# Hybrid attention and HGRN2 layer on eight cores: attention key blocks shifted by 64 positions

### Which function is being tuned?

```python
D_MODEL, BATCH, SEQ = 1024, 8, 4096
DILATED_PATTERNS = ((128, 1), (512, 4), (2048, 16))   # window, dilation
ATTN_BLOCK = 128
...
def _dilated_window_attn(q, k, v, window, dilation):
    ...
    scores = jnp.einsum('bhrnqe,bhrnke->bhrnqk', qb, kw) * (e ** -0.5)
    qi = jnp.arange(ATTN_BLOCK)[:, None]
    kj = jnp.arange(2 * ATTN_BLOCK)[None, :]
    dist = ATTN_BLOCK + qi - kj
    band = (dist >= 0) & (dist <= span)          # span = window // dilation = 128
    ...
    p = jnp.exp(scores - m[..., None])
    l = jnp.sum(p, axis=-1)
    o = jnp.einsum('bhrnqk,bhrnke->bhrnqe', p, vw)
...
    num = sum(wts[i][..., None] * outs[i][0] for i in range(len(outs)))
    den = sum(wts[i] * outs[i][2] for i in range(len(outs)))
...
    proj = hn @ w_in[layer]                      # 8 parts of 512 columns: 8 attention heads of 64, 4 HGRN2 heads of 128
    ...
    mixed = jnp.concatenate([y_attn, y_hgrn], axis=-1)
    x = x + mixed @ w_out[layer]
return _rmsnorm(x, final_norm_w)
```

### What does the change do?

The key blocks are shifted by 64 positions against the query blocks. The keys from 64 before a query block's start to 64 after it form one full block for its 128 queries (units "a", "A4", "A1"; in the first half of the sequence the dilation-16 units stay as they were). What is left of the band are two quarters of 64 keys and 64 queries: own keys 64 to 127 with the block's second 64 queries (LOW, on partitions 0 to 63), and the keys 128 to 65 before the start with its first 64 queries (HIGH, partitions 64 to 127). They form units "b" (dilation 16) and "B" (dilations 4 and 1 together). The quarters that are empty are not computed. The number of units falls from 184 to 144; score matmuls go from 936 to 2,008 and value matmuls from 1,176 to 2,008, of which 768 in each case have 128 columns and 1,240 have 64 columns and cover 64 of the 128 rows. The value tiles are loaded with the shift, their edges by loads of their own. Scores and values are issued one unit at a time and no longer two. GpSimd masks a, b and A4, VectorE B and A1.

```diff
     t = 4 * (q % 32) + q // 32
-    am = np.concatenate([(t >= k), (t <= k)], axis=1).astype(np.float32)
+    half = q[:, 0:64]
+    th = 4 * (half % 16) + half // 16
+    low = k < 64
+    am = np.concatenate([(k - 64 <= t) & (t <= k + 64)] + [np.where(low, k <= u, k - 64 >= u) for u in (half, th)], axis=1).astype(np.float32)
...
-            V4[i] = sb(f"V4_{i}", [128, 4, 5, 192], BF16)
-            V1[i] = sb(f"V1_{i}", [128, 17, 192], BF16)
+            V4[i] = sb(f"V4_{i}", [128, 4, 6, 192], BF16)
+            V1[i] = sb(f"V1_{i}", [128, 18, 192], BF16)
...
-        msk1 = sb("msk1", [128, 2, 4, 128], BF16)
+        mskA = sb("mskA", [128, 2, 4, 128], BF16)
+        mskB = sb("mskB", [128, 2, 8, 64], BF16)
         Pa = [sb(f"Pa{i}", [128, 2, 512], BF16) for i in range(5)]
-        Pp4 = sb("Pp4", [128, 2, 512], BF16)
-        Pp1 = sb("Pp1", [128, 2, 128], BF16)
-        P4 = [sb(f"P4_{i}", [128, 2, 512], BF16) for i in range(6)]
-        P1 = [sb(f"P1_{i}", [128, 2, 512], BF16) for i in range(6)]
+        PA4 = [sb(f"PA4_{i}", [128, 2, 512], BF16) for i in range(3)]
+        PB = [sb(f"PB_{i}", [128, 2, 512], BF16) for i in range(3)]
+        PA1 = [sb(f"PA1_{i}", [128, 2, 512], BF16) for i in range(3)]
         accF = [sb(f"accF{i}", [128, 2, 512], F32) for i in range(2)]
...
         units = []
         for s in range(8):
             b, c = divmod(s, 4)
-            for n in range(4 if b == 0 else 8):
-                units.append((s, "a", n, 0))
-            if b:
-                units.append((s, "p4", 4, 0))
-                units.append((s, "p1", 4, 0))
+            for n in H4:
+                if b:
+                    units.append((s, "b", n))
+                units.append((s, "a", n))
             for st in range(4 * b, 4 * b + 4):
-                for kind in ("d4", "d1"):
-                    for k in range(2):
-                        units.append((s, kind, st, k))
+                for kind in ("A4", "B", "A1"):
+                    units.append((s, kind, st))
         NU = len(units)
-        at = {u: g for g, u in enumerate(units)}
         last_of = {u[0]: g for g, u in enumerate(units)}
-        last_a = {u[0]: g for g, u in enumerate(units) if u[1] == "a"}
+        last_a = {u[0]: g for g, u in enumerate(units) if u[1] in ("a", "b")}
         NSUM = 32
-
-        def keys(d, r, j):
-            s0 = r + d * 128 * j
-            return slice(s0, s0 + d * 127 + 1, d)
-
-
-        def queries(b, d, r, j, nb):
+        LOW, HIGH, ALL = slice(0, 64), slice(64, 128), slice(0, 128)
+
+        def keys(d, r, p0, count):
+            s0 = r + d * p0
+            return slice(s0, s0 + d * (count - 1) + 1, d)
...
+        def queries(d, r, j, half=None):
             if d == 16:
-                first, dims = 2048 * j + 128 * (r % 4) + r // 4, [[512, 4], [4, 32]]
-            elif d == 4:
-                first, dims = 512 * j + 128 * r, [[512, nb], [1, 128]]
-            else:
-                first, dims = 512 * (j // 4) + 32 * (j % 4), [[32 if j % 4 < 3 else 416, nb], [128, 4], [1, 32]]
-            return first - b * HB, [x for x in dims if x[1] > 1]
+                return 128 * (r % 4) + r // 4 + (1024 * half if half else 0), [[512, 4 if half is None else 2], [4, 32]]
+            if d == 4:
+                return 512 * (j % 4) + 128 * r + (64 * half if half else 0), [[1, 128 if half is None else 64]]
+            return 512 * (j % 16 // 4) + 32 * (j % 4) + (16 * half if half else 0), [[128, 4], [1, 32 if half is None else 16]]
+
+
+        def sums(d, r, j, half=None):
+            if d == 16:
+                return r // 4 + (256 * half if half else 0), [[128, 4 if half is None else 2], [4, 32]]
+            if d == 4:
+                return 128 * r + (64 * half if half else 0), [[1, 128 if half is None else 64]]
+            return 32 * (j % 4) + (16 * half if half else 0), [[128, 4], [1, 32 if half is None else 16]]
...
+        def blocks_of(g):
+            s, kind, n = units[g]
             b = s // 4
+            d16 = [(16, n + 4 * a, b) for a in H4]
+            d4 = [(4, r, n) for r in H4]
+            d1 = [(1, 0, 4 * n + j) for j in H4]
+            return {"a": d16, "b": d16, "A4": d4, "A1": d1, "B": d4 + d1}[kind]
+
+        def halves(g):
+            return units[g][1] in ("b", "B")
+
...
+        def parts_of(g):
+            for i, (d, r, j) in enumerate(blocks_of(g)):
+                if halves(g):
+                    res.append((d, r, j, LOW, 64 * i, 1))
+                    if j:
+                        res.append((d, r, j, HIGH, 64 * i, 0))
+                elif d == 16 and j == 0:
+                    res.append((d, r, j, ALL, 128 * i, None))
+                else:
+                    res.append((d, r, j, ALL if j else HIGH, 128 * i, None))
+        def first_key(d, j, rows, half):
+            if half == 1:
+                return 128 * j + 64
+            if half == 0:
+                return 128 * j - 128
+            if d == 16 and j == 0:
+                return 0
+            return 128 * j - 64 + rows.start
+
+
+        def value_tile(s, d, r, j, half):
+            b = s // 4
+            if d == 16:
+                return V16[:, r, 0 if half is None else 1, :]
+            at = 1 if half is None else 2 if half else 0
+            if d == 4:
+                return V4[s % 2][:, r, j - 4 * b + at, :]
+            return V1[s % 2][:, j - 16 * b + at, :]
+
...
+        half_unit, last_use = {}, {}
+        for g, (s, kind, n) in enumerate(units):
+            if kind == "A1" or kind == "a" and s >= 4:
+                half_unit[g] = g - 1
+            last_use[g] = g + 2 if halves(g) else g + 1
         prob_prev, seen = {}, {}
...
-        ADD_LAG, SQ_LAG, SUM_LAG, Y_LAG = LAG, LAG + 2, LAG + 4, LAG + 6
+        ADD_LAG, SQ_LAG, SUM_LAG, Y_LAG = LAG, LAG + 2, LAG + 3, LAG + 5
...
+        def v_rows(c, d, r, p0, blocks):
+            dims = [[768 * d, 128 if blocks else 64]] + ([[768 * d * 128, blocks]] if blocks else []) + [[1, 192]]
+            return bass.AP(v_t, 768 * (r + d * p0) + 192 * c, dims)
+        def v_edge(c, d, p0):
+            return bass.AP(v_t, 768 * d * p0 + 192 * c, [[768 * d, 64], [768, d], [1, 192]])
+            i = bass.AP(v_t, 768 * 16 * 64 * b + 192 * c, [[768 * 16, 128], [768, 16], [1, 192]])
+            e.dma_start(out=V16[:, :, 0, :], in_=i).then_inc(s_V16, 16)
+            if b:
+                e.dma_start(out=V16[LOW, :, 1, :], in_=v_edge(c, 16, 192)).then_inc(s_V16, 16)
+                e.dma_start(out=V16[HIGH, :, 1, :], in_=v_edge(c, 16, 0)).then_inc(s_V16, 16)
+            t = V4[s % 2]
+                e.dma_start(out=t[:, r, 2 - b:5, :], in_=v_rows(c, 4, r, 64 + 384 * b, 3 + b)).then_inc(s_V4[s % 2], 16)
+            e.dma_start(out=t[HIGH, :, 1 - b, :], in_=v_edge(c, 4, 384 * b)).then_inc(s_V4[s % 2], 16)
+            e.dma_start(out=t[LOW, :, 5, :], in_=v_edge(c, 4, 448 + 512 * b)).then_inc(s_V4[s % 2], 16)
+            t = V1[s % 2]
+            e.dma_start(out=t[:, 2 - b:17, :], in_=v_rows(c, 1, 0, 64 + 1920 * b, 15 + b)).then_inc(s_V1[s % 2], 16)
+            e.dma_start(out=t[HIGH, 1 - b, :], in_=v_rows(c, 1, 0, 1920 * b, 0)).then_inc(s_V1[s % 2], 16)
+            e.dma_start(out=t[LOW, 17, :], in_=v_rows(c, 1, 0, 1984 + 2048 * b, 0)).then_inc(s_V1[s % 2], 16)
...
-                for ks, qs, col, w in score_blocks(g):
+                for d, r, j, rows, col, half in parts_of(g):
+                    ks = keys(d, r, first_key(d, j, rows, half), rows.stop - rows.start)
+                    first, dims = queries(d, r, j, half)
+                    w = 128 if half is None else 64
                     for hh in range(2):
                         hp = slice(hh * 64, (hh + 1) * 64)
-                        ins = e.matmul(out=like(t[:, hh, col:col + w], qs[1]), lhsT=kTb[s % 2][hp, ks], rhs=query_ap(qTb[s % 2], hh * 64, *qs), start=True, stop=True)
+                        ins = e.matmul(out=like(t[rows, hh, col:col + w], dims), lhsT=kTb[s % 2][hp, ks], rhs=query_ap(qTb[s % 2], hh * 64, first, dims), start=True, stop=True)
                 ins.then_inc(s_sc, 1)
...
+                mine = parts_of(g)
+                if halves(g):
+                    now, then = [(g, p) for p in mine if p[3] is LOW], []
+                else:
+                    now, then = [(g, p) for p in mine if p[3] is ALL], [(g, p) for p in mine if p[3] is HIGH]
+                if g in half_unit:
+                    then += [(half_unit[g], p) for p in parts_of(half_unit[g]) if p[3] is HIGH]
+                elif kind == "A4" and not now:
+                    now, then = then, []
+                todo = now + then
+                if kind == "B" and n == 0:
+                    e.wait_ge(s_pv, g)
+                for i, (gp, (d, r, j, rows, col, half)) in enumerate(todo):
+                    if then and i == len(now):
+                        e.wait_ge(s_pv, half_unit[g] + 1)
+                    first, dims = sums(d, r, j, half)
```

(94 more changed lines are left out.)

101 lines of the change are left out of this document (26 added, 75 removed).

### What does the profiler show before the change?

One profiled execution on the slowest core, in us unless ns is written; L12 is line 12 of the kernel. 1 busy time (PEld: TensorE's weight loads), 2 busy tenths in 40 slices (PEclk: granted clock), 3 DMA queues, 4 the chain that ended last, 5 costly groups with the idle time before them and its releaser, 6 DMA issues.

```text
span 955.0 us, 20336 instructions; the slowest of 8 cores (942.9 to 955.0 us)
## 1 busy us (share of the span) xinstructions
PE 847.5 (89%) x5792; PEld 455.9 (48%) x5792; DVE 594.1 (62%) x888; ACT 606.9 (64%) x966; POOL 433.9 (45%) x474
## 2 busy tenths in 40 slices
PE   2888989999999999999999787887798888899996
PEld 1344445445444444454454444554465565544443
DVE  5366385475475464653752522888876777787766
ACT  3455457466466565674574456988889889854444
POOL 5252355455366147255452464564686676500000
PEclk9999999999999999999999897988999999999999
DMA  9995523415215125124122456567775863689996
GB/s 186 175 212 130 142 67 106 116 45 147 70 58 165 45 73 150 38 89 144 40 73 57 117 144 178 100 143 166 208 190 152 191 163 81 192 233 309 301 324 252
DMA packets 126874, 137.85 MB, mean 144 GB/s; under 512 B 67120, under 2 KB 108848, under 8 KB 126256
## 3 DMA queue, kind: packets, MB, share of 16 engines
q1 hardware_dynamic: 106528, 107.85, 39.0%
q0 software_dynamic: 10112, 12.58, 8.3%
q10 hardware_dynamic: 10128, 16.12, 6.3%
HBM read 104.55 MB, written 42.47 MB: 154 GB/s over the span
## 4 chain that ended last, share of the span: by engine, by line
PE 61%; DVE 11%; ACT 10%; issue 10%; DMA 5%; ACTq 1%; POOL 1%; DVEq 1%; SPq 0%; another core or an unknown queue 0%; POOLq 0%
PE pp L473 25%; PE pO L1502 7%; PE pp L471 6%; PE pc L1449 6%; PE pc L1451 6%; DMA W_ak<-w_in 5%; PE psc L1471 4%; ACT P L1532 4%; DVE CUM L912 3%; ACT Pa L1532 1%; PE ptr L497 1%; DVE accF L1596 1%; DVE Y1b L1607 1%; DVE P L1579 1%; ACT E L733 1%
## 5 line engine op out<-in xcount | busy, mean ns | idle before, releaser
L1532 ACT ACTIVATE P<-psc 128x1024 bf16<-128x1024 f32 (+2 forms) x128 | 114.8, 955 | 17.3 <-PE psc L1471 17.1
L1067 POOL TENSOR_TENSOR qdec<-QS,E 128x512 bf16<-128x512 f32 x32 | 46.1, 1440 | 142.8 <-ACT E L736 106.9
L1471 PE MATMUL psc<-qTb,kTb 64*128 64x128 bf16 (+1 forms) x936 | 82.4, 290 | 25.9 <-ACT P L1532 15.5
L1502 PE MATMUL pO<-P,V 128*128 128x128 bf16 (+1 forms) x752 | 77.7, 250 | 11.2 <-ACT LNRb L1547 4.5
L1059 POOL TENSOR_SCALAR stB<-stS,gt 128x128 bf16<-128x128 f32 x96 | 56.3, 601 | 64.4 <-DVE stS L966 64.4
L904 DVE CAST Vt<-pp 128x512 bf16<-128x512 f32 x32 | 21.4, 686 | 102.1 <-PE pp L471 101.7
L1653 POOL TENSOR_SCALAR_AFFINE_SELECT P<-P 128x512 bf16<-128x512 bf16 x64 | 54.8, 861 | 61.9 <-ACT P L1532 61.9
L1075 POOL TENSOR_TENSOR yh<-Y,SG 128x512 bf16<-128x512 f32 x32 | 50.2, 1598 | 64.0 <-ACT SG L668 64.0
L1471 PEld LDWEIGHTS psc<-qTb,kTb 64*128 64x128 bf16 x936 | 43.3, 125 | 56.3 <-issue 51.0
L1502 PEld LDWEIGHTS pO<-P,V 128*128 128x128 bf16 x752 | 54.5, 105 | 32.8 <-issue 29.4
L1449 PE MATMUL pc<-WO,yT 128*128 128x512 bf16 x256 | 65.7, 379 | 0.0
(11 more groups left out here) (154 smaller groups left out, 1910.4 us busy)
## 6 DMA issues: line engine op xcount, KB each, us to landing
zt<-x SPq DMA_DIRECT2D x32, 512.0 KB, 11.9
out<-zt SPq DMA_DIRECT2D x32, 512.0 KB, 11.8
xt<-x ACTq DMA_DIRECT2D x24, 512.0 KB, 6.2
V<-v_scr SPq DMA_DIRECT2D x14, 768.0 KB, 9.1
v_scr<-vst SPq DMA_DIRECT2D x32, 192.0 KB, 1.9
qk_scr<-qst SPq DMA_DIRECT2D x32, 128.0 KB, 2.4
qk_scr<-kst SPq DMA_DIRECT2D x32, 128.0 KB, 2.3
yh_scr<-yh SPq DMA_DIRECT2D x32, 128.0 KB, 5.3
```

What stands on the lines that cost most here:

```text
L1471: ins = e.matmul(out=like(t[:, hh, col:col + w], qs[1]), lhsT=kTb[s % 2][hp, ks], rhs=query_ap(qTb[s % 2], hh * 64, *qs), start=True, stop ...
L1502: ins = e.matmul(out=out, lhsT=vb[:, hh * 64:hh * 64 + 128], rhs=like(prob(gp)[:, hh, col:col + w], dims), start=g in opens and n_ == 0, s ...
L1532: e.activation(out=cols_of(prob(g)[:], g), in_=cols_of(psc[ring_of_unit[g] % 2][:], g), func=AF.Exp, scale=0.125).then_inc(s_exp, 1)
```

### How long did it take before?

| | |
|---|---|
| time, median of 3 runs | 954.72 us (953.49 to 955.87) |
| the profiled execution | 956.59 us; span of its slowest core 955.0 us |
| PE (TensorE matmul) busy | 847.5 us (89%), 5792 matmuls |
| PEld (TensorE weight load) busy | 455.9 us (48%) |
| DVE (VectorE) busy | 594.1 us (62%) |
| ACT (ScalarE) busy | 606.9 us (64%) |
| POOL (GpSimd) busy | 433.9 us (45%) |
| chain of work that ended last | PE 61%, DVE 11%, ACT 10%, issue 10%, DMA 5% |

### What was expected?

TensorE was to bound the attention stage: about 215 us of work plus some 25 us for switches, about 240 us, and some 10 us of waits give 250 us, 7 us over before; forecast 962 us, range 936 to 990.

### What happened to the run time?

Slower: a run takes 4.2% more time than it did.

| | before | after |
|---|---|---|
| time, median | 955.3 us (4 runs, 953.49 to 955.92) | 994.8 us (4 runs, 993.56 to 995.67) |
| ratio after to before | | 1.0416, 95% interval 1.0395 to 1.0437 |
| span of the slowest core | 955.0 us | 993.7 us |
| first score matmul to first output product, that core | 579.3 to 836.5 us: 257 us | 575.1 to 873.3 us: 298 us |
| PE matmuls; ACT busy in the whole run | 5792; 606.9 us | 7696; 580.2 us |

The account below looks back on a forecast made before the run.

Parts of the forecast that it names:

- ScalarE falls from 216 to about 180 us and no longer sets the pace: Attention stage, ScalarE: fewer and smaller exponentials, about 177 us before and 140 us after, cut its work to about 180 us.
- a clean matmul of 64 columns costs about 30 ns: Attention stage, TensorE: about 30 ns for 64 columns, about 55 ns for 128, so columns alone decide.
- 215 us of clean work: Attention stage, TensorE: work grows by only some 13 us from 202 us, before strided operands and switches.
- The term of 10 us for waits: Attention stage: some 10 us of waits for exponentials on top of TensorE's work of about 240 us.
- The term of 25 us for changes between scores and values and between full and half rows: Attention stage, TensorE: 288 score-value changes in place of 184, full-half changes in 48 units, about 0.15 us exposed each.
- The strongest way to the other side: Attention stage: half-row matmuls overlap, switches hide, stage about 225 us, kernel 937 us; chance of faster by over 0.3%: 0.3.

### Why the prediction had the direction right and the size and the cause wrong

The kernel went from 955.3 to 994.8 us (ratio 1.0416). The forecast was 962 us, with 936 to 990 us as its range. The change was to take work from ScalarE at the price of more and smaller matmuls on TensorE. Point by point:

**The main cause: TensorE's clock in the attention stage.** The granted clock of the stage fell from a mean of 0.93 to 0.71 on the slowest core, so TensorE spent more than half of the stage at 1.2 in place of 2.4 GHz (the levels are 0.50 and 1.00, and 0.71 is 58% at the lower). Its work took 34 us longer over the whole stage (213 to 247 us), its idle time grew by 6 us (45 to 51 us). What keeps the clock down is how little of the array the new matmuls use. The quarters of the band are computed with matmuls of 64 of the 128 rows (values) and of 64 rows by 64 columns of the array (scores), 1,240 of 2,008 in each case. (Score matmuls had 64 rows before too; the values had all 128.) With one difference, that the quarters' value matmuls read all 128 rows, at the same count, columns, weight loads and order, the clock of 600 to 840 us went from 0.65 to 0.74 up to 0.90 to 0.93 on all cores and the kernel took 972.9 us (ratio 1.0161), though its waits were no shorter. So about 2.5 of the 4.2 points are the clock. One added full matmul of 512 columns in each of the 144 units, 31 us or more of pure extra work, brought the clock to 0.88 to 0.96 and cost no time at all: 992.0 us (1.0357, interval 1.0291 to 1.0423, against 1.0395 to 1.0437). Busy share does not tell this: at the low level TensorE was busy in 5.5 of each 6 us. In the kernel before, the same clock fell after idle moments too, but rose again within 3 to 7 us; after the change 6 to 8 of the falls on a core lasted 13 to 34 us, while with full rows none lasted over 14 us. The Trainium skill, page "TensorE: Matmul & The Clock Gate", section "What's actually happening", says that "the default state is throttled, and activity releases the throttle". The traces agree on the two levels (0.50 and 1.00), and the run with full rows shows that work on half of the rows does less to release it than the same number of full matmuls.

**The second cause: stops in TensorE's instructions.** After the change TensorE stood still for 8.6 to 20.1 us a core with nothing in the profile to wait for, where it had 0.3 us at most before. The kernel before with each matmul of the attention cut in two halves, with the same array work, got stops of 10.5 to 24.0 us and took 975.1 us (1.0209, interval 1.0145 to 1.0273) at nearly the same clock (0.92 to 0.94, against 0.93 to 0.96). So the number of matmuls alone costs 16 to 20 us in that kernel. Loads beside the attention are part of it: with full rows and most of these loads left out, the stops were 3.8 to 8.7 us and the time 962.3 us (1.0047). The stops also start falls of the clock; leaving out most loads of the dilation-16 value tile alone halved them (mean of the cores 12.6 to 6.5 us) and took away only 1 point of the time, since the clock stayed at 0.72 to 0.83. And in the kernel after with scores and values issued for two units at a time, with the same number of matmuls, the stops were only 3.4 to 8.5 us at the lowest clock of all, 0.61 to 0.66: the stops do not keep the clock down, and something beside the number of matmuls and the loads sets how long they are. The prediction had no term for them.

**The step "ScalarE falls from 216 to about 180 us and no longer sets the pace" was right.** It worked 184 us in the stage after the change, and TensorE's waits for its exponentials fell from 19.3 to 2.9 us. The gain never arrived, as TensorE was the limit in its place and other waits filled the room. Even with the clock up and most loads gone, first score to first output product took 257 us, just as before the change.

**The step "a clean matmul of 64 columns costs about 30 ns" was right, and the clean work was, if anything, put too high.** The forecast had it grow by 13 us (by its own distances, 30 and 55 ns, it is about 8). With full rows and most loads left out, at a clock of 0.93 against 0.91, TensorE worked 211 us over the whole stage, against 213 us before. At full clock value matmuls of the quarters follow each other by 28 ns ((0.64 - 0.22) / 15), and 32 quarter scores take 0.56 us, 11 ns each, as they overlap. The Trainium skill, page "TensorEngine Tiling (Array Packing)", section "Key Properties", says that different tiles run their weight loads and matmuls in parallel; the 11 ns agree.

**The step that failed is the clock at which all this was counted.** All terms of the sum for TensorE (215 us of clean work, 25 us for switches) took over the distances of a stretch at full clock. The forecast quoted the row that showed a clock of 0.93 for the stage and did not ask what held it there, so it put the change of clock at nothing. Measured, the clock was 0.71: the 231 us in which TensorE was busy hold no more clock cycles than the 202 us of before (roughly, 231 x 0.71 is 164 and 202 x 0.93 is 188); they are longer because each cycle is.

**The term of 10 us for waits failed too, and the direction was luck.** It counted only waits for exponentials. TensorE's idle time was 41 us before (243 less 202) and 47 us after (278 less 231), now 13.3 us for the head norm, 20.0 us of stops and 14 us of others, of which only 2.9 us for exponentials. So the forecast put the work 38 us above that of before (13 clean, 25 for changes), where the run with the clock up and few loads showed no growth, and the waits 31 us below those of before, where the same run had 46 us against 45. The difference of these two errors is the 7 us that made the forecast "slower"; what made the kernel slower stood nowhere in it.

**The term of 25 us for changes between scores and values and between full and half rows had no such size.** Where eight full-row value matmuls are followed by half-row ones, the next group starts 0.56 us after the first; where all have full rows, six are followed after 0.35 us. Taking 58 ns for each matmul ((0.51 - 0.22) / 5, from six that last 0.51 us), that leaves 0.10 us against none for the change of rows. From 32 quarter scores to full-row values it is 0.15 us (the values start after 0.50 us, and 32 times 11 ns are 0.35 us). From scores on 64 rows to values on 64 rows it is next to nothing (eight scores from 771.33, values from 771.56 us). So a change of shape costs 0.10 to 0.15 us, as the forecast had it, but not every change between scores and values is one: in the units of dilations 4 and 1 there are five for every three units. If it were so in all 144 units, that would be 240 in place of the 184 of before, 6 to 8 us more, which is my estimate. With the units put in pairs again the kernel took 1028.7 us, 3.3% more than with single units, but with 24 us of waits for the squares of the head norm where the single order has 4 us, so this says nothing on the price of changes.

**The strongest way to the other side, quarters that overlap and changes that hide, so that the stage takes 225 us, was half true.** The quarter matmuls do overlap and many of the changes hide. It still gave a wrong time (937 us): first for the clock, and then because TensorE's idle time stayed, 46 us even in the run with the clock up and few loads, whose stage took 257 us.

Left open: the quarter scores stayed quarters in every run with shifted blocks, so their share in holding the clock down is not known. The last 0.5 point, and the head norm wait that grew from 4.8 to between 13 and 15 us with three units to a group in place of four, were not taken apart. That the stops are instructions arriving late is inferred from their place, from the count of matmuls and from the loads, and why they are shorter with units in pairs is not known.

### What carries over to other kernels?

Leaving out the empty parts of a block pays only if what is left still fills the array: cutting full matmuls into half-row and quarter ones can take TensorE's clock away, and here that cost more than ScalarE gained. Count the idle time of the busiest engine from its row as well: of the 41 us here about half (19.3 us) were waits for the exponentials that the change makes cheaper. Before counting a change to TensorE's work in nanoseconds, read the granted clock of that stretch, see how quickly it comes back after a fall, and ask whether the new shapes would still bring it back. Count instructions too: twice the matmuls at the same array work cost 2% here, with stops that show up only as "issue".

### What was not expected of the hardware?

- Half-row value matmuls of 64 columns cost the same as full-row ones at full clock (0.64 us for sixteen of either), yet the stage ran at 0.65 to 0.74 of the clock with the one and at 0.90 to 0.93 with the other.
- Added full matmuls of 31 us or more were free, as the clock they brought back (0.65 to 0.74 up to 0.88 to 0.96) paid for them.
- TensorE can stand still for up to 5.8 us in the middle of a run of independent matmuls while the data queues are full. The kernel with 2,112 matmuls in the attention had practically none of this (0.3 us); with 4,016 and 4,224 it was 9 to 24 us under the same loads, but 3.4 to 8.5 us for 4,016 in pairs of units, at the lowest clock.
